# Two chunks of expert weights issued before the sample's tiles are done, and one chunk per expert loaded in two parts

## The chip, the cores and the metric

One core of one Trainium2 chip runs the whole program. The engines are TensorE (PE, its weight loads PEld), VectorE (DVE), ScalarE (ACT), GpSimd (POOL) and SyncE (SP, which here only issues DMAs); 16 DMA engines move the data between HBM and SBUF. The metric is the device time of one execution in microseconds. The kernel before took 2446.43 us, the median of 3 runs (2444.66 to 2447.69).

## The reference, cut to what matters

An encoder layer is applied to a prompt of 512 tokens and to a sample of 256 tokens with shared weights. A mixer (a state-space branch and a pooling branch, gated and added to `merged`) is projected by `w_o` and added to `x`. Then each of 16 experts picks its best tokens of either group (64 of the prompt, 32 of the sample) and runs a gated MLP on them in fp32:

```python
x = x + merged @ w_o
probs = softmax(rms_norm(x) @ w_router)
aff, idx = lax.top_k(probs.T, cap)                 # 16 experts, cap = seq / 8
xe = t[idx]
hid = silu(xe @ w_gate) * (xe @ w_up)              # 1024 -> 2816
ye = (hid @ w_down) * aff                          # 2816 -> 1024
x = x + zeros.at[idx].add(ye)
```

The expert weights are 16 x 3 x 1024 x 2816 words of four bytes, 553.6 MB of the 669.72 MB that are read. Each is used once.

## The kernel before, in words

The program has a mixer (to about 1036 us) and the experts' stage (from about 1049 us). Each engine runs its own program in the order in which it is written; semaphores join them, and nothing is planned at run time. SP's program is the order of the weight loads.

**The experts' weights as chunks.** The 22 tiles of 128 hidden units of an expert are cut into blocks of 8, 8 and 6. A block has six chunks: four with its gate and up weights (`gu` 0 to 3, a quarter of the 1024 inputs each) and two with its down weights (`dn`). `chunk(c)` gives the order in which TensorE uses them, 18 per expert, 288 in all. `load_part` (lines 168 to 178) issues the DMA of one chunk: 128 partitions, each with 16384, 12288 or 8192 contiguous bytes. Chunk c goes into slot c mod 10 of a ring of ten slots of 16 KB per partition, with one semaphore per slot, `s_raw[c % RAW]`, which a load raises by 16. TensorE waits for it in `loaded` (line 2416) before the chunk's first matmul. `load` (line 2186) makes SP wait until TensorE has used the chunk ten back before it issues the next one into that slot. `SLOT_ORDER` (line 69) says where in SBUF each slot lies.

**What lies in the slots before.** The ten slots overlap the mixer's tensors. The first three of them lie exactly over `h_hi` and `h_lo`, two tensors of [128, 8, 768] words that hold the high and the low part of the merged activations (a value is split into two parts so that three matmuls give its fp32 product; `three` lists them). `merged_high` (line 815, on ACT) writes slice i of `h_hi`, and `merged_low` (line 1624, on DVE) slice i of `h_lo`, for i = 0 to 7. `rows_out(t, k0, k1)` (line 1359) multiplies the 128 tokens of tile t by `w_o`; tiles 0 to 3 are the prompt's, tiles 4 and 5 the sample's (`NTP` is 4, `NT` is 6). It raises `s_o` by one per tile. So no slot among the first three is free before `s_o` is 6.

**SP around there.** In the mixer's program (lines 509 to 529) SP issues chunks 0 and 1 (into slots that do not overlap `h_hi` and `h_lo`), then per tile t a store of the residual `xa`, the load of the input tile t + 2, and for the prompt's tiles the store of the normed rows `h2`; the last thing is the store of the prompt's probabilities. In the experts' program (lines 2195 to 2210) it waits for `s_o` to be 6 and issues chunks 2 to 6, waits for the prompt's gathered rows to be turned and for the `xa` stores, issues 7 and 8, waits in `listed` for every `h2` and probability store and the lists, issues chunk 9 and two small loads, and then chunks 10 to 287 one by one through `load`.

**Beside the loads.** Per expert, POOL issues one indirect gather of 96 rows of `h2` into `xe` and one indirect scatter-add of 96 rows of `ye` into `xa`. At the end SP loads six tiles of `xa` back (line 2216) for the final norm.

Of the kernel before, what the change touches and what calls it, by code (L numbers as in the profile page):

```python
# [23 lines left out]
F32 = mybir.dt.float32  # L24
# [3 lines left out]
ALU = mybir.AluOpType  # L28
ACT = mybir.ActivationFunctionType
AX_X = mybir.AxisListType.X  # L30

P = 128
D = 1024
KD = D // P
SEQS = (512, 256)
T = sum(SEQS)
NT = T // P
NTP = SEQS[0] // P
# [18 lines left out]
E = 16  # L57
# [4 lines left out]
BLOCKS = (8, 8, 6)  # L62
NB = len(BLOCKS)
KS = 4
DOWN_AT = 4
PARTS = (KS + 2) * NB * E
EARLY_RAW = 3
HELD_RAW = 5
SLOT_ORDER = (4, 9, 0, 1, 2, 3, 8, 5, 7, 6)
RAW = 10  # L70
CW = DOWN_AT * D

RAW_END = (RAW - 1) * CW
# [31 lines left out]
def three(a_hi, a_lo, b_hi, b_lo):  # L105

    return (a_hi, b_hi), (a_hi, b_lo), (a_lo, b_hi)
# [39 lines left out]
def chunk(c):  # L147

    if c < KS:
        return "gu", 0, c  # L150
    b, j = divmod(c - KS, KS + 2)
    kind, i = (("gu", 0), ("dn", 0), ("gu", 1), ("gu", 2), ("dn", 1), ("gu", 3))[j]
    if b == NB * E - 1:
        kind, i = (("dn", 0), ("dn", 1))[j]
    return kind, b + (kind == "gu"), i
# [9 lines left out]
    return D * (DOWN_AT if i == 0 else n - DOWN_AT)  # L165


def load_part(sp, A, raw, s_raw, c):

    kind, b, i = chunk(c)  # L170
    e, own = divmod(b, NB)
    n = BLOCKS[own]
    at = 3 * sum(BLOCKS[:own]) * D + sum(columns(n, "gu", j) for j in range(KS if kind == "dn" else i))
    if kind == "dn":
        at += sum(columns(n, "dn", j) for j in range(i))
    w = columns(n, kind, i)
    src = A["w_e"][e:e + 1, at * P:(at + w) * P].rearrange("e (p n) -> p (e n)", p=P)
    sp.dma_start(raw[c % RAW][:, 0:w], src).then_inc(s_raw[c % RAW], 16)


def mixer(nc, block, signals, A, cst, acs, ys, us, gx, h2, xa, prob, idx, idx_p, held, e_raw, s_eraw):
# [4 lines left out]
    with ExitStack() as ctx:  # L186
        a = Alloc(nc, ctx, signals)
        ident, tri_f, tri_b, ones, neg_half = cst
        h_hi, h_lo, edge, pscale, nw, fo, raw, wx_hi, wx_lo = held
        with ExitStack() as scan:  # L190
            b = Alloc(nc, scan)
# [5 lines left out]
            with ExitStack() as first:  # L197
                e = Alloc(nc, first)
# [11 lines left out]
                v, r, ex, z, q, p, dt, dA, acum, tot = (e.sb(f"h_{n}", [P, NT, NH])  # L210
                                                        for n in ("v", "r", "e", "z", "q", "p", "dt", "dA", "acum", "tot"))
# [17 lines left out]
        with ExitStack() as proj:  # L229
            up_a = Alloc(nc, proj)  # L230
            gt = up_a.sb("g_tab", [P, 2, 3, T])
# [4 lines left out]
            for g in range(G - 2):  # L236
# [24 lines left out]
        wo_hi, wo_lo = ([w[:, 0], w[:, 1], *(t[:, k] for k in range(KD - 2))]  # L261
                        for w, t in ((wx_hi, wo_hi_t), (wx_lo, wo_lo_t)))
        xin, x2, hh = (rows_t[:, i * 2 * D:(i + 1) * 2 * D].rearrange("p (s n) -> p s n", s=2) for i in range(3))
        out_buf = (fo[:], yt[:].rearrange("p i n -> p (i n)"))
        pad = room[:, 0:2 * CONV_IN].rearrange("p (s n) -> p s n", s=2)
        th = room[:, 2 * CONV_IN:2 * CONV_IN + 2 * CONV_OUT].rearrange("p (s n) -> p s n", s=2)
# [25 lines left out]
        p_o = pp  # L292
# [7 lines left out]
        s_raw = a.sems("s_raw0", "s_raw1")  # L300
# [3 lines left out]
        s_yh, s_yl, s_yl7, s_ga, s_gb, s_mg, s_mh, s_ml = a.sems(  # L304
            "s_yh", "s_yl", "s_yl7", "s_ga", "s_gb", "s_mg", "s_mh", "s_ml")
# [17 lines left out]
        s_o, s_x2, s_sq2, s_rs2, s_h, s_t, s_ht, s_l, s_mx, s_nb, s_e, s_den, s_pr = a.sems(  # L323
            "r_o", "r_x2", "r_sq", "r_rs", "r_h", "r_t", "r_ht", "r_l", "r_mx", "r_nb", "r_e", "r_den", "r_prob")
# [14 lines left out]
        parts = ((0, SEQS[0]), (SEQS[0], T))  # L339
# [102 lines left out]
        def _(sp):  # L442
# [75 lines left out]
            for t in range(NT):  # L518
                if t == NT - 1:
                    sp.wait_ge(s_pr, 1)  # L520
                    sp.dma_start(probs_of(0, NTP), prob[:, 0:NTP]).then_inc(m_pr, 16)
                    break
                sp.wait_ge(s_x2, t + 1)
                sp.dma_start(xa[t * P:(t + 1) * P, :], x2[:, t % 2, :]).then_inc(s_xa[t % 2], 16)
                if t + 2 < NT:
                    sp.dma_start(xin[:, t % 2, :], A["x"][t + 2]).then_inc(s_x[t % 2], 16)
                if t < NTP:
                    sp.wait_ge(s_h, t + 1)
                    sp.dma_start(h2[t * P:(t + 1) * P, 0:D], hh[:, t % 2, :]).then_inc(s_h2[t % 2], 16)

        @block.gpsimd
        def _(pool):
# [137 lines left out]
        def _(act):  # L670
# [143 lines left out]

            def merged_high(i):
                act.wait_ge(s_mg, i + 1)
                act.activation(h_hi[:, i, :], gt[:, i % 2, 0, :], ACT.Copy).then_inc(s_mh, 1)

            def turned_y(gy, c):
                if gy is not None:  # L820
# [280 lines left out]
            t = NT - 1  # L1101
# [14 lines left out]
        def _(pe):  # L1116
# [241 lines left out]

            def rows_out(t, k0, k1):

                if k0 == 0:
                    pe.wait_ge(*((s_ga, KD - 1 + t) if t < 2 else (s_x2, t - 1)))
                for k in range(k0, k1):
                    pe.wait_ge(s_ml, k + 1)
                    pe.wait_ge(*((s_wl, ssm_weight(2 * KD + k) + 1) if k < 2 else (s_wol, k - 1)))
                    for n in range(2):
                        cols = slice(n * 512, (n + 1) * 512)
                        for i, (m, w) in enumerate(three(h_hi, h_lo, wo_hi, wo_lo)):
                            mm = pe.matmul(p_o[t % 2][:, cols], m[:, k, t * P:(t + 1) * P], w[k][:, cols],  # L1369
                                           start=(k == 0 and i == 0), stop=(k == KD - 1 and i == 2))  # L1370
                if k1 == KD:
                    mm.then_inc(s_o, 1)
# [88 lines left out]
            for lo, hi in parts:  # L1461
                for c in range(lo // P, hi // P):
                    mm = pe.matmul(p_bc[:, c * P:(c + 1) * P], rstd_x[:, c:c + 1].to_broadcast([P, P]), ident[:],
                                   start=True, stop=True)
                mm.then_inc(s_rows, 1)
            pe.wait_ge(s_wdn, 1)
            for c in range(NT):
                for k in range(KD):
                    mm = pe.matmul(p_dt[:, c, :], hT[:, k, c * P:(c + 1) * P], wdt[:, k, :],
                                   start=(k == 0), stop=(k == KD - 1))  # L1470
# [8 lines left out]
            for c in range(NT):  # L1479
                for t, w in ((p_f, tri_f), (p_b, tri_b), (p_tot, ones)):  # L1480
                    mm = pe.matmul(t[:, c, :], w[:], dA[:, c, :], start=True, stop=True)
            mm.then_inc(s_cum, 1)
            for c in range(NTP):
                for d, w in enumerate((tri_f, tri_b)):
                    mm = pe.matmul(p_T[d * G * H:(d + 1) * G * H, c * P:(c + 1) * P], dAd[:, d, c, :], w[:],
                                   start=True, stop=True)
# [3 lines left out]
            for c in range(NTP, NT):  # L1490
                for d, w in enumerate((tri_f, tri_b)):
                    mm = pe.matmul(p_T[d * G * H:(d + 1) * G * H, (c - NTP) * P:(c - NTP + 1) * P], dAd[:, d, c, :],
                                   w[:], start=True, stop=True)
# [10 lines left out]
        def _(dve):  # L1504
# [117 lines left out]
                    merged_low(i)  # L1622

            def merged_low(i):
                t_a = gt[:, i % 2, 0, :]
                dve.wait_ge(s_mh, i + 1)
                dve.tensor_tensor(h_lo[:, i, :], t_a, h_hi[:, i, :].bitcast(F32), ALU.subtract).then_inc(s_ml, 1)

            def masked_cb(gs, c):

# [383 lines left out]
            for i in range(len(shares) + 1):  # L2014
                if i < len(shares):
                    k, lo, hi = shares[i]
# [8 lines left out]
                if i:  # L2025
                    k, lo, hi = shares[i - 1]
# [76 lines left out]
def experts(nc, block, signals, cleared, mixed, prompted, picked, A, cst, raw, s_raw, h2, xa, idx, idx_p, outs):  # L2103

    with ExitStack() as ctx:
# [78 lines left out]
        @block.sync  # L2184
        def _(sp):
            def load(c):

                kind, b, i = chunk(c - RAW)
                if kind == "gu" and i == KS - 1:
                    sp.wait_ge(s_gu, GROUPS * (b + 1))  # L2190
                else:
                    sp.wait_ge(s_use, used(kind, b, i))
                load_part(sp, A, raw, s_raw, c)

            sp.wait_ge(s_o, NT)
            for c in range(2, 7):
                load_part(sp, A, raw, s_raw, c)
            sp.wait_ge(s_xt, 1)
            sp.wait_ge(s_pr, 2)
            for sem in s_xa:  # L2200
                sp.wait_ge(sem, 16 * NT // 2)
            for c in range(7, 9):
                load_part(sp, A, raw, s_raw, c)
            sp.wait_ge(s_xt, 2)
            listed(sp)
            load_part(sp, A, raw, s_raw, 9)
            sp.dma_start(nfin[:], A["norm_final"].partition_broadcast(P)).then_inc(f_n, 16)
            sp.dma_start(idx_o[:], idx[CAPS[0]:SLOTS, E - 1:E]).then_inc(f_io, 16)
            for c in range(RAW, PARTS):
                load(c)  # L2210
            for c in range(PARTS - RAW, PARTS - RAW + 2):
                kind, b, i = chunk(c)
                sp.wait_ge(*((s_gu, GROUPS * (b + 1)) if kind == "gu" else (s_use, used(kind, b, i))))
            sp.wait_ge(s_sc, 16 * (E - 1))
            for t in range(NT):
                sp.dma_start(xf[t], xa[t * P:(t + 1) * P, :]).then_inc(f_x[t], 16)
            for t in range(NT):
                out, row = (outs[0], t * P) if t < NTP else (outs[1], (t - NTP) * P)
                sp.wait_ge(f_o, t + 1)
                sp.dma_start(out[0, row:row + P, :], of[t]).then_inc(f_out, 16)  # L2220
            sp.wait_ge(f_out, 16 * NT)
# [190 lines left out]
        def _(pe):  # L2412
            def loaded(kind, b, i):

                c = CHUNK_OF[kind, b, i]
                pe.wait_ge(s_raw[c % RAW], 16 * (c // RAW + 1))
                return raw[c % RAW]

            def gate_up(b, i, groups=range(GROUPS)):
# [227 lines left out]
```

## Time and profile before

| | |
|---|---|
| median of 3 runs | 2446.43 us |
| profiled execution | 2446.22 us, span 2444.0 us |
| mean granted TensorE clock | 0.992 |
| PE busy | 2396.0 us (98%), 22095 matmuls |
| DVE busy | 1074.3 us (44%) |
| DMA | 707.00 MB, mean 289 GB/s |
| sync queue q1 | 627.34 MB, 63.2% of 16 engines' span |
| loads of `w_e` by line 178 | 288 |

Times are from the span's start. The page cuts the span into 40 slices of 61 us; its GB/s row shows when the DMA engines are in full use. The chain of waits is followed back from the last instruction: at each step it goes to what released the instruction, so a DMA stands in it with its whole time from issue to landing. Matmuls are pipelined and overlap in the records; the gap before a weight load is not all lost time. A DMA share of 1.00 means that all 16 engines had a packet all the time; packets that overlap on one engine can bring it a little over 1.

### The profile page before, as it was taken

The numbers are of one execution on the slowest core, as the hardware profiler recorded it, in microseconds if no ns is written. First come the engines' busy times: TensorE is split into PE (matmuls) and PEld (weight loads), VectorE is DVE, ScalarE is ACT, GpSimd is POOL, SyncE is SP. The second block draws the span as 40 slices with busy tenths as digits, with TensorE's granted clock in tenths as the row PEclk, the third lists the DMA queues.
The fourth block names the chain that finished last, engine by engine and source line by source line (L and its number), as shares of the span: only waits on it lengthen the run. The fifth ranks groups of instructions, "written<-read, shape, count | busy, mean of one in ns | idle before, by whom it ended". The sixth has DMA issues, their size and how long they took to land.

```text
span 2444.0 us, 49822 instructions
## 1 busy us (share of the span) xinstructions
PE 2396.0 (98%) x22095; PEld 1640.6 (67%) x22095; DVE 1074.3 (44%) x2029; ACT 514.6 (21%) x1059; POOL 306.4 (13%) x418
## 2 busy tenths in 40 slices
PE   9899999999999999999999999999999999999996
PEld 9798999899898888835655555555555444445453
DVE  6989889888987634412221221222122121212213
ACT  5445444444534412100000000000000000000001
POOL 0313332441341000000000000000000000000001
PEclk9899999999999999999999999999999999999998
DMA  5133334223335535399999999999999999999996
GB/s 183 56 126 98 98 106 126 89 95 126 109 118 209 205 138 222 126 404 415 408 420 408 415 409 419 414 409 420 408 417 410 420 415 408 420 408 417 419 411 246
DMA packets 88486, 707.00 MB, mean 289 GB/s; under 512 B 11632, under 2 KB 15856, under 8 KB 51408
## 3 DMA queue, kind: packets, MB, share of 16 engines
q1 hardware_dynamic: 64656, 627.34, 63.2%
q0 software_dynamic: 14272, 56.60, 7.5%
q10 hardware_dynamic: 9344, 19.88, 2.2%
q8 instruction: 174, 2.85, 0.5%
q14 instruction: 40, 0.33, 0.0%
HBM read 669.72 MB, written 34.06 MB: 288 GB/s over the span
## 4 chain that ended last, share of the span: by engine, by line
PE 80%; DMA 15%; DVE 3%; issue 1%; ACT 1%; POOL 0%; ACTq 0%; SPq 0%; POOLq 0%; DVEq 0%
PE p_gu L2438 29%; PE pp L1132 17%; DMA raw<-in_w_e 12%; PE p_y L2456 8%; PE pp L1340 6%; PE pp L1176 5%; PE p_y L2459 4%; PE pp L1369 2%; PE p_z L2459 2%; PE pdg L1227 2%; DMA raw_first<-in_w_e 1%; PE off_banks L1210 1%; DMA raw<-xa 1%; PE ptr L1194 1%; PE pp L1448 1%
## 5 line engine op out<-in xcount | busy, mean ns | idle before, releaser
L2438 PE MATMUL p_gu<-raw,xT 128*32 128x512 f32 (+1 forms) x8304 | 894.7, 558 | 5.3 <-DMA raw<-in_w_e 4.3
L2438 PEld LDWEIGHTS p_gu<-raw,xT 128*32 128x32 f32 x8304 | 384.1, 110 | 392.4 <-issue 280.7
L2334 DVE SCALAR_TENSOR_TENSOR tg<-tg,p_gu 128x256 f32<-128x256 f32 (+1 forms) x144 | 57.5, 399 | 1076.6 <-ACT tg L2298 1072.2
L2456 PE MATMUL p_y<-raw,hidT 128*32 128x384 f32 x3744 | 432.5, 486 | 0.0
L2298 ACT ACTIVATE tg<-p_gu 128x256 f32<-128x256 f32 (+1 forms) x144 | 52.9, 367 | 1276.0 <-PE p_gu L2438 1276.0
L2459 PE MATMUL p_y<-raw,hidT 128*32 128x256 f32 x1248 | 320.3, 379 | 0.0
L1132 PE MATMUL pp<-h_hi,wx_hi 128*128 128x256 f32 (+1 forms) x832 | 295.0, 355 | 0.5 <-ACT fo L710 0.5
L1132 PE MATMUL pp<-h_hi,wx_lo 128*128 128x256 f32 (+1 forms) x832 | 281.5, 338 | 0.0
L1132 PE MATMUL pp<-h_lo,wx_hi 128*128 128x256 f32 (+1 forms) x832 | 280.8, 337 | 0.0
L2459 PEld LDWEIGHTS p_y<-raw,hidT 128*32 128x32 f32 x1248 | 137.3, 110 | 87.5 <-issue 25.2
L2456 PEld LDWEIGHTS p_y<-raw,hidT 128*32 128x32 f32 x3744 | 146.3, 109 | 70.5 <-issue 45.1
L2459 PE MATMUL p_z<-raw,hidT 128*32 128x256 f32 x624 | 185.5, 379 | 0.0
L1132 PEld LDWEIGHTS pp<-h_hi,wx_lo 128*128 128x128 f32 x832 | 157.9, 190 | 17.8
L1132 PEld LDWEIGHTS pp<-h_hi,wx_hi 128*128 128x128 f32 x832 | 158.5, 190 | 16.1 <-ACT fo L710 0.7
L1132 PEld LDWEIGHTS pp<-h_lo,wx_hi 128*128 128x128 f32 x832 | 158.6, 191 | 15.2
L1565 DVE SCALAR_TENSOR_TENSOR room<-room,conv_tab 128x772 f32<-128x772 f32 x128 | 135.3, 1057 | 3.7 <-ACT room L737 1.1
L1508 DVE TENSOR_TENSOR wx_lo<-w_raw,wx_hi 128x1024 fp32r<-128x1024 f32 (+1 forms) x78 | 93.8, 1204 | 78.8 <-ACT wx_hi L676 78.7
L2246 POOL DMA_INDIRECT xa<-ye,idx_s x15 | 22.0, 1466 | 750.6 <-ACT ye L2306 750.6
L1176 PE MATMUL pp<-wz_hi,h_hi 128*128 128x256 f32 x384 | 109.6, 285 | 0.0
L1176 PE MATMUL pp<-wz_hi,h_lo 128*128 128x256 f32 x384 | 108.3, 282 | 0.0
L1176 PE MATMUL pp<-wz_lo,h_hi 128*128 128x256 f32 x384 | 108.1, 282 | 0.0
L676 ACT ACTIVATE wx_hi<-w_raw 128x1024 fp32r<-128x1024 f32 (+1 forms) x78 | 80.4, 1032 | 129.5 <-PE pp L1340 74.2
(283 smaller groups left out, 3322.1 us busy)
## 6 DMA issues: line engine op xcount, KB each, us to landing
raw<-in_w_e SPq DMA_DIRECT2D x185, 2048.0 KB, 34.4
raw<-in_w_e SPq DMA_DIRECT2D x58, 1536.0 KB, 34.6
raw_first<-in_w_e SPq DMA_DIRECT2D x23, 2048.0 KB, 35.8
w_raw<-in_w_x SPq DMA_DIRECT2D x48, 512.0 KB, 3.5
dec<-acs POOLq DMA_DIRECT2D x48, 512.0 KB, 4.8
raw<-in_w_e SPq DMA_DIRECT2D x16, 1024.0 KB, 35.4
w_raw<-in_w_g SPq DMA_DIRECT2D x24, 512.0 KB, 3.5
g_tab<-gx POOLq DMA_DIRECT2D x8, 1152.0 KB, 5.9
```

What stands on the lines that cost most here:

```text
L676: act.activation(unit(n, 0), raw[:, n % 2, 0:width(n)], ACT.Copy).then_inc(s_wh, 1)
L1132: mm = pe.matmul(pp[slot % 2][:, n0:n1], w[:, n % 2, k * P:(k + 1) * P], h[:, k, n0:n1], start=(k == 0 and i == 0), stop=(k == KD - 1 and ...
L1176: mm = pe.matmul(pp[j % 2][:, part * GW:(part + 1) * GW], h[:, k, c * P:(c + 1) * P], w[:, k // (KD // 2), cols], start=(k == 0 and i == 0 ...
L1227: mm = pe.matmul(pdg[:, h * HD:(h + 1) * HD], dec[:, c % DEC, 0, h, :], xtok[:, c, h * HD:(h + 1) * HD], start=True, stop=True)
L1340: mm = pe.matmul(pp[i % 2][:, n0:n1], w[:, half, k * P:(k + 1) * P], x[:, kk % 2, n0:n1], start=(kk == 0 and j == 0), stop=(kk == 2 * KD - ...
L1508: dve.tensor_tensor(unit(n, 1), raw[:, n % 2, 0:width(n)], unit(n, 0).bitcast(F32), ALU.subtract)\
L1565: ins = dve.scalar_tensor_tensor(out=u[:, j, :], in0=pad[:, j % 2, k:k + CONV_OUT], scalar=conv_tab[:, g, w0 + k:w0 + k + 1], in1=u[:, j, ...
L2298: act.activation(tg[:, r % 2, 0:w], p_gu[r % GROUPS][:, 0:w], ACT.Tanh, scale=0.5).then_inc(s_tg, 1)
L2334: dve.scalar_tensor_tensor(out=tg[:, r % 2, 0:w], in0=tg[:, r % 2, 0:w], scalar=1.0, in1=p[:, 0:w], op0=ALU.add, op1=ALU.mult).then_inc(s_ ...
L2438: mm = pe.matmul(p_gu[g][quad(q), 0:w], xT[:, e % 2, k * SLOTS + 32 * g:k * SLOTS + 32 * (g + 1)], slot[:, at:at + w], start=(k == 0), sto ...
L2456: pe.matmul(y_first[half][quad(g), :], hidden(g), w[:, half * 3 * P:(half + 1) * 3 * P], start=first, stop=last)
L2459: mm = pe.matmul(y_last[g], hidden(g), w[:, LAST_AT:D], start=first, stop=last)
```

## The change

Three things change.

1. Two more chunks (2 and 3) are issued in the mixer's program: when SP has issued the prompt's last `h2` store (t = 3), it waits for `s_o` to be 4 and issues them. The experts' program starts its first batch at chunk 4. For that, the prompt's and the sample's parts of the merged activations lie apart: the prompt's high part fills slot place 0, the prompt's low part place 2, and both parts of the sample place 1; `SLOT_ORDER` gives chunk 3 place 2 and chunk 4 place 1. `merged_high` and `merged_low` write a slice in two instructions (512 and 256 columns), and `rows_out` reads the parts by tile.
2. Once per expert, for the last `gu` chunk of the second block (4096 columns), `load_part` issues two DMAs: 3584 columns as before, and the last 512 columns from a new input `w_a` of shape [16 experts, 8, 17, 512], of which [8, 16, 512] is read. The outer dimension of that source is 8; the 17th row is padding, so that the two outer dimensions don't merge.
3. `landed` counts 32 instead of 16 for such a chunk in the semaphore values that TensorE waits for.

```diff
-EARLY_RAW = 3
+EARLY_RAW = 4
-SLOT_ORDER = (4, 9, 0, 1, 2, 3, 8, 5, 7, 6)
+SLOT_ORDER = (4, 9, 0, 2, 1, 3, 8, 5, 7, 6)
+APART = 512
+EIGHTHS = 8
...
+def in_two(c):
+    kind, b, i = chunk(c)
+    return kind == "gu" and i == KS - 1 and b % NB == 1
+
+def landed(c):
+    return 16 * sum(2 if in_two(before) else 1 for before in range(c % RAW, c + 1, RAW))
...
-    sp.dma_start(raw[c % RAW][:, 0:w], src).then_inc(s_raw[c % RAW], 16)
+    own = w - APART if in_two(c) else w
+    sp.dma_start(raw[c % RAW][:, 0:own], src[:, 0:own]).then_inc(s_raw[c % RAW], 16)
+    if in_two(c):
+        sp.dma_start(raw[c % RAW][:, own:w], A["w_a"][e, :, 0:P // EIGHTHS, :]).then_inc(s_raw[c % RAW], 16)
...
+        hi_all, lo_all = (t[:].rearrange("p k t -> p (k t)") for t in (h_hi, h_lo))
+        split = KD * SEQS[0]
+        m_hi = [t.rearrange("p (k t) -> p k t", k=KD) for t in (hi_all[:, 0:split], hi_all[:, split:KD * T])]
+        m_lo = [t.rearrange("p (k t) -> p k t", k=KD) for t in (lo_all[:, KD * T - split:KD * T], lo_all[:, 0:KD * T - split])]
...
+                if t == NTP - 1:
+                    sp.wait_ge(s_o, NTP)
+                    load_part(sp, A, e_raw, s_eraw, 2)
+                    load_part(sp, A, e_raw, s_eraw, 3)
...
-                act.activation(h_hi[:, i, :], gt[:, i % 2, 0, :], ACT.Copy).then_inc(s_mh, 1)
+                for m, (lo, hi) in zip(m_hi, parts):
+                    ins = act.activation(m[:, i, :], gt[:, i % 2, 0, lo:hi], ACT.Copy)
+                ins.then_inc(s_mh, 1)
...
+                own, row = (0, t * P) if t < NTP else (1, (t - NTP) * P)
-                        for i, (m, w) in enumerate(three(h_hi, h_lo, wo_hi, wo_lo)):
-                            mm = pe.matmul(p_o[t % 2][:, cols], m[:, k, t * P:(t + 1) * P], w[k][:, cols],
+                        for i, (m, w) in enumerate(three(m_hi[own], m_lo[own], wo_hi, wo_lo)):
+                            mm = pe.matmul(p_o[t % 2][:, cols], m[:, k, row:row + P], w[k][:, cols],
...
-                dve.tensor_tensor(h_lo[:, i, :], t_a, h_hi[:, i, :].bitcast(F32), ALU.subtract).then_inc(s_ml, 1)
+                for m, m_h, (lo, hi) in zip(m_lo, m_hi, parts):
+                    ins = dve.tensor_tensor(m[:, i, :], gt[:, i % 2, 0, lo:hi], m_h[:, i, :].bitcast(F32), ALU.subtract)
+                ins.then_inc(s_ml, 1)
...
             sp.wait_ge(s_o, NT)
-            for c in range(2, 7):
+            for c in range(4, 7):
                 load_part(sp, A, raw, s_raw, c)
...
-                pe.wait_ge(s_raw[c % RAW], 16 * (c // RAW + 1))
+                pe.wait_ge(s_raw[c % RAW], landed(c))
```

## Rows read from the trace of the kernel before

**Rows 1.** The page: busy us (share, instructions); GB/s in 40 slices.
```profile
PE 2396.0 (98%) x22095; PEld 1640.6 (67%) x22095; DVE 1074.3 (44%) x2029; ACT 514.6 (21%) x1059; POOL 306.4 (13%) x418
...
GB/s 183 56 126 98 98 106 126 89 95 126 109 118 209 205 138 222 126 404 415 408 420 408 415 409 419 414 409 420 408 417 410 420 415 408 420 408 417 419 411 246
```

**Rows 2.** The chain that ended last, by line.
```profile
by line: PE p_gu L2438 28.7%; PE pp L1132 17.4%; DMA raw<-in_w_e 11.5%; PE p_y L2456 7.7%; PE pp L1340 5.6%; PE pp L1176 5.0%; PE p_y L2459 3.6%; PE pp L1369 2.5%; PE p_z L2459 1.9%; PE pdg L1227 1.6%; DMA raw_first<-in_w_e 1.5%; PE off_ban
```

**Rows 3.** The same chain in order of time: start us, us, what.
```profile
950.65 21.87 PE pp L1369 x96
...
1036.75 10.94 DMA xe<-h,idx_p
...
1608.42 4.72 PE p_gu L2438 x44
...
1778.76 4.72 PE p_gu L2438 x44
...
2382.65 5.36 PE p_gu L2438 x48
2391.01 27.01 DMA raw<-xa
```

**Rows 4.** Waits of the weight loads: us in total, times, longest.
```profile
PEld p_gu L2438 <- DMA raw<-in_w_e: 10.4, 13, 1.5
```

**Rows 5.** Line 178, issue to landing, in windows 1100:1185 and 1865:1950.
```profile
DMA to landing us min/median/max: 21.1/27.0/28.6
...
DMA to landing us min/median/max: 33.0/38.5/42.2
```

**Rows 6.** Windows: us, busy us (x) per engine, PEclk, DMA share, GB/s.
```profile
2392.00:2396.00 4.00, 4.00 (x58) 2.22 (x54) 0.00 (x0) 0.00 (x0) 0.00 (x0) 1.00 0.99 396
2396.00:2400.00 4.00, 4.00 (x57) 2.08 (x52) 0.00 (x0) 0.00 (x0) 0.00 (x0) 1.00 0.74 312
...
2408.00:2418.00 10.00, 10.00 (x139) 6.28 (x133) 3.26 (x9) 2.15 (x5) 0.00 (x0) 1.00 0.50 204
```

**Rows 7.** DMA queues in 1400:2400: packets, MB, share of 16 engines.
```profile
q8 instruction: 88, 1.44, 0.6%
```

**Rows 8.** Windows as in rows 6: beside a gather, and none.
```profile
1541.00:1547.00 6.00, 6.00 (x85) 3.11 (x81) 0.00 (x0) 0.00 (x0) 0.00 (x0) 1.00 1.02 319
1549.00:1590.00 41.00, 41.00 (x454) 22.13 (x450) 8.02 (x19) 3.56 (x9) 1.46 (x1) 1.00 1.01 426
```

**Rows 9.** SyncE's issues in order of time, 985 to 1110.
```profile
1007.22 0.32 SPq L529 DMA_DIRECT2D h<-rows  x1
1019.57 0.32 SPq L524 DMA_DIRECT2D xa<-rows  x1
...
1030.75 38.87 SPq L178 DMA_DIRECT2D raw<-in_w_e  x8
```

**Rows 10.** Windows as in rows 6, around the start of the experts' loads.
```profile
1007.00:1020.00 13.00, 12.59 (x68) 10.34 (x67) 6.95 (x17) 1.97 (x10) 0.00 (x0) 1.00 0.16 62
...
1070.00:1100.00 30.00, 30.00 (x320) 12.73 (x316) 1.71 (x4) 0.77 (x2) 2.28 (x4) 1.00 1.01 390
```

**Rows 11.** Line 178, issue to landing of the two loads of window 1048.8:1049.6.
```profile
DMA to landing us min/median/max: 20.5/22.7/24.8
```

**Rows 12.** SyncE's own waits, 1020 to 1075.
```profile
SPq L2182 <- DMA h<-rows: 9.9, 1, 9.9
SPq L2182 <- DMA h<-prob: 9.4, 1, 9.4
```

**Rows 13.** Lines 817 and 1627, all eight outputs: ns min/median/max.
```profile
L817 ACT ACTIVATE h_hi<-g_tab x8: 845/846/847, 837.2 to 954.0; 128x768 fp32r<-128x768 f32 x8
...
L1627 DVE TENSOR_TENSOR h_lo<-g_tab,h_hi x8: 951/958/959, 838.1 to 955.0; 128x768 fp32r<-128x768 f32 x8
```

**Rows 14.** Timeline at the end: VectorE, and TensorE's last matmuls.
```profile
2422.90 1.28 DVE L2383 SCALAR_TENSOR_TENSOR raw<-raw,rstdf,nfin 128x1024 f32<-128x1024 f32 x1 [0.71 <-POOL rstdf L2275]
...
2423.61 0.38 PE L2459 MATMUL p_z<-raw,hidT 128*32 128x256 f32 x1
```

More of the change, by code:

```diff
@@ L1624, in merged_low @@
             def merged_low(i):
-                t_a = gt[:, i % 2, 0, :]
                 dve.wait_ge(s_mh, i + 1)
-                dve.tensor_tensor(h_lo[:, i, :], t_a, h_hi[:, i, :].bitcast(F32), ALU.subtract).then_inc(s_ml, 1)
+                for m, m_h, (lo, hi) in zip(m_lo, m_hi, parts):
+                    ins = dve.tensor_tensor(m[:, i, :], gt[:, i % 2, 0, lo:hi], m_h[:, i, :].bitcast(F32), ALU.subtract)
+                ins.then_inc(s_ml, 1)
             def masked_cb(gs, c):
@@ L2602 @@
     w_e = np.concatenate(parts, axis=1)
+    w_a = gu[..., BLOCKS[0]:BLOCKS[0] + BLOCKS[1], :].reshape(E, P, KS, -1)[:, :, KS - 1, -APART:]
+    w_a = np.pad(w_a.reshape(E, EIGHTHS, P // EIGHTHS, APART), ((0, 0), (0, 0), (0, 1), (0, 0)))
     tri = np.tri(P, dtype=np.float32)
@@ L2630 @@
         "w_e": w_e,
+        "w_a": w_a,
         "norm_final": w["norm_final_w"],
```

## The prediction

> **What bounds the kernel now.** I read the page's busy times first [rows 1]: TensorE (PE) is busy for 98% of the span, and from the 18th of 40 slices on the DMA engines stand at 9 tenths as well, at 404 to 420 GB/s. That second stretch is the experts' stage, and two limits lie close together in it. The chain of waits [rows 2] gives 28.7% to line 2438 and 11.5 + 1.5% to the loads of `w_e`, so both end something.
>
> The chain in order of time tells which one ends last, and where. The same piece of line 2438, the last chunk of a block, comes back once an expert: at 1608.42 and, two experts later, at 1778.76 [rows 3], so 170.34 / 2 = 85.17 us is TensorE's own pace. Its last one starts at 2382.65, seven experts on. That is 603.89 us where 7 x 85.17 = 596.19 would do, so 7.70 us are lost, all after 1778. The table of waits names the loads as releasers [rows 4]; its 10.4 us on the weight loads are gaps before them, which overlap running matmuls, so I take the 7.7 us of the shift.
>
> Why so late? The time from issue to landing of a chunk (median of an expert's chunks) rises steadily [rows 5]: 27.0 us around 1142, 38.5 around 1907, where it stops because TensorE waits and new issues come later. The queue falls behind by (38.5 - 27.0) = 11.5 us before it hurts. Over the 14.6 experts from 1142 to 2383 the loads fall behind by 11.5 + 7.7 = 19.2 us, or 1.3 us an expert.
>
> Which part falls behind is seen at the end [rows 6]. At 2392 the DMA share is 0.99, at 2396 0.74, and from 2408 to 2418 exactly 0.50 with 204 GB/s: half of the engines have nothing left while the other half still has some 10 to 20 us. The early half ends at about 2401 (between 0.99 and 0.50), the late half at about 2418 (a tile of `xa` issued at 2391.01 lands 27.01 us later [rows 3]): 17 us apart, 17 / 14.6 = 1.2 us an expert. So the late half loses 1.3 us an expert against TensorE, the early half 0.1, and a chunk counts as landed only with its slowest engine. A candidate for the cause is the instruction queue q8: 88 packets in 1000 us, 0.6% of 16 engines [rows 7], so 96 us, or 8.2 us an expert; on eight engines alone that would be 1.0 us an expert for each, near the 1.2.
>
> **The change, part by part.**
>
> First, the split chunk. A chunk of 2048 KB becomes 3584 columns as before and 512 columns (4 x 512 x 128 = 262 KB) with an outer dimension of 8. The row shows the rate of one engine: 426 GB/s / 16 = 26.6 GB/s in a quiet stretch [rows 8], so 16 KB take 0.62 us. If those 262 KB go over eight engines, each of the eight carries 32 KB instead of 16 KB (+0.62 us an expert) and each of the others none (-0.62 us). If the eight are the early half, the late half falls behind by 1.3 - 0.62 = 0.7 us an expert and the early half by 0.1 + 0.62 = 0.7: balanced.
>
> [...]
>
> Bounds for the split: it is 16 more issues on SP, about 0.32 us each [rows 9], on a queue that issues some 30 us ahead; nothing. Descriptors of 2 KB and writes into partitions that other engines fill may cost more. The nearest row is the gather, which also writes rows across engines [rows 8]: from 1541 to 1547 the rate is 319 instead of 426 GB/s, so 6 x (1 - 319/426) = 1.5 us of all engines for 0.40 MB (96 rows of 1040 words by the code, itself 0.94 us at 426). By that the split would cost up to 0.262 / 0.40 x 1.5 = 1.0 us an expert on every engine; the lower end is 0. A small step below zero is excluded, the bytes being the same. I take 0.2, since a plain load has no list to follow.
>
> Second, the early chunks. Chunks 2 and 3 now go out once the prompt's four tiles are done. SP issues the fourth `h2` store at 1007.22 and then has nothing until 1019.57, and the first of the eight loads of 1030.75 waits for all tiles [rows 9]. The DMA share from 1007 to 1020 is 0.16 [rows 10]: 4.19 MB at 426 GB/s are 9.8 us that fit in there. What SP has behind them is the `xa` store and the probabilities' store, from 1019.57 on; they would land by 1025, and the gather that needs the latter starts at 1036.75 [rows 3]. This costs nothing; if it did, that gather (10.94 us, on the chain) would move one for one, at most by 1 us by these times.
>
> The gain is that 9.8 us of work are out of the queue when the saturated stretch begins. Chunk 8 now lands at 1049.3 + 24.8 = 1074.1 [rows 11]; it would at 1064.3. Chunk 9 cannot follow at once: SP waits until about 1069.3 for ACT's stores of `h2` and of the probabilities (9.9 and 9.4 us [rows 12]), which share the engines with the loads and would end a little sooner. So 2 to 5.5 us of the 9.8 are idle, and the head start is 4 to 8 us; I take 6. From 1070 on the engines are full (1.01 [rows 10]) and the head start is kept. TensorE is not waiting for chunks here, so by itself it gives nothing before 1827.
>
> Third, the split tiles. `merged_high` and `merged_low` do two pieces where they did one, 8 times each. One piece of 768 columns takes ACT 846 and DVE 958 ns [rows 13], so the second piece costs between 0 and as much again; I take a fifth, 0.2 us on each, since only its fixed part is new. It lies beside TensorE's projection (line 1340) for outputs 0 to 6; behind the last one lie the first five of eight slices of two tiles of line 1369, 10/16 x 21.87 = 13.7 us [rows 3]. Nothing; uncovered it would be 0.4 us, at most 1.8. The matmuls read the same shapes.
>
> **The sum.** Room before a wait: 11.5 now, 11.5 + 6 = 17.5 then. Need over 14.6 experts: (0.7 + 0.2) x 14.6 = 13.1 us. It fits, so all 7.7 us go. At the end, the third norm holds DVE until 2424.18 while the last-but-one sums of TensorE are done by about 2423.8 [rows 14]; with the tiles landed earlier another 0.4 us go. The rest, from 2424 on, is DVE, stores and the scatter behind TensorE's last matmul and stays. Profiled execution: 2446.22 - 7.7 - 0.4 = 2438.1 us; it lies 0.2 us below the median of 2446.43, so I predict 2438. TensorE is then the bound to the end, so more is not to be had: the floor is 2437.
>
> **The rivals.**
> A, the forecast: 2438.
> B, only the head start works. The split gives nothing because bytes moved to another engine still go to the same partitions. [...] Against it: the late half is late by something that is not the load's bytes, as all engines have equal shares. Then the need stays 19.2, the room is 17.5, and 1.7 us stay: 2446.2 - 6.0 - 0.4 = 2440; with a head start of 4, 2442. [...]
> C, slower: the eight that get more are or become the last. If they are the late half, it falls behind by 1.3 + 0.62 = 1.9 an expert, 27.9 over the stage, minus 17.5 leaves 10.4 us of waits instead of 7.7: 2449. With the gather's price on top (1.0 each) it is 25: 2463. It is slower from (17.5 + 7.7) / 14.6 = 1.73 us an expert on. For it: no row says which half is late, and with the gather's price even the early half would need 1.7. [...]
> D, no effect: the head start is lost in the wait for ACT's stores and the split is neutral: 2446. Against it: the queue would have to be idle for all of 9.8 us, and it holds chunks until 1064.
>
> **How the numbers follow.** A 0.53, B 0.25, C 0.12, D 0.10. What a measurement of this kernel can tell from no change is about 0.2%, 4.9 us: faster means under 2441.5. A is faster, B in 0.15 of its 0.25, C slower in 0.11. Faster 0.68, same 0.21, slower 0.11. The range 2435.5 to 2446.5 holds A and B and half of D; C and what lies under the floor are left out, 0.17.
>
> **What the profile will show.** If right: SP issues two loads at about 1007.6; the DMA share from 1007 to 1020 is near 0.9; issue to landing is about 21 us in the expert around 1142 and stays under 37; no wait of weight loads on `w_e`; 85.17 us between experts to the end; the DMA share in the last 10 us is well off 0.50, both halves ending together; 16 loads of 256 KB. B would show the old slope in the landing times and a share of 0.50 again; C a steeper slope and waits that start before 1827. I am wrong if the gather at 1036 moves, if chunk 9 comes later than 1070, or if the landing times around 1142 stay at 27.

## The result, and the profile after

The changed kernel took 2475.42 us, the median of 5 runs (2471.16 to 2476.59), against 2446.59 us before. The ratio is 1.012 (95% interval 1.0109 to 1.0131): slower by 29 us where 8 us less were forecast. The profiled execution has a span of 2469.3 us.

The page: busy us, GB/s in 40 slices, the shares of the chain, as in [rows 1, 2].

```profile
PE 2397.1 (97%) x22095; PEld 1620.0 (66%) x22095; DVE 1074.7 (44%) x2037; ACT 515.1 (21%) x1067; POOL 306.1 (12%) x418
...
GB/s 182 55 124 114 91 102 131 95 89 107 128 127 230 177 139 215 262 374 402 418 400 415 410 406 399 410 412 400 411 416 400 407 401 410 399 406 411 403 392 182
...
PE 69%; DMA 27%; DVE 2%; issue 1%; ACT 1%; SPq 0%; POOL 0%; ACTq 0%; POOLq 0%; DVEq 0%
```

TensorE does the same work. The 16 DMA engines are still busy all the time (share 1.01 from 1100 to 2300, as before), yet the rate is lower, 407 GB/s there instead of 414: where [rows 1] alternate between 408 and 420, slices of 399 to 403 come back again and again. The waits say at which loads (total, times, longest), against 10.4 us of [rows 4]:

```profile
PEld p_gu L2466 <- DMA raw<-in_w_a: 20.9, 9, 4.8
PEld p_gu L2466 <- DMA raw<-in_w_e: 16.2, 13, 2.3
...
PEld p_gu L2466 <- DMA raw_first<-in_w_a: 3.6, 2, 2.2
```

The chain in order of time, a late stretch. Twice an expert TensorE had waited for a load before it started a chunk: once it is the new one, out for 37 us, and nine chunks later a whole one of `w_e`, out for 35. From 1960.67 to 2049.53 is one expert: 88.86 us instead of 85.17.

```profile
1923.47 37.16 DMA raw<-in_w_a
1960.67 5.36 PE p_gu L2466 x48
...
1968.67 34.99 DMA raw<-in_w_e
2003.71 5.36 PE p_gu L2466 x48
...
2012.08 37.41 DMA raw<-in_w_a
2049.53 5.36 PE p_gu L2466 x48
...
2100.87 37.66 DMA raw<-in_w_a
2138.58 5.36 PE p_gu L2466 x48
```

Two of the waits cost more than themselves. TensorE had stood still for 2.1 us before 1607.2 and for 4.4 us before 2406.6, and right behind each of these waits its granted clock is half of full speed for 3.4 us (0.50 in the clock records, from 1608.1 and from 2406.8), some 1.7 us of work lost each time. Other waits of some 2 us, such as the one before 1960.67, have no fall behind them. The first of the two (columns as in rows 6):

```profile
1602.00:1607.00 5.00, 3.12 (x44) 1.69 (x34) 0.00 (x0) 0.00 (x0) 0.00 (x0) 1.00 1.02 376
1607.00:1612.00 5.00, 4.80 (x32) 1.37 (x36) 1.28 (x3) 0.38 (x1) 0.00 (x0) 0.66 1.00 422
```

The early chunks did what was forecast. SP's issues, and the window of the two loads (columns as in rows 6), to be held against [rows 9, 10] (at this point this execution is 3.7 us earlier than the one before):

```profile
1003.55 0.32 SPq L549 DMA_DIRECT2D h<-rows  x1
1003.91 1.26 SPq L192 DMA_DIRECT2D raw<-in_w_e  x2
...
1027.08 34.16 SPq L192 DMA_DIRECT2D raw<-in_w_e  x6
1061.29 0.77 SPq L194 DMA_DIRECT2D raw<-in_w_a  x1
```

```profile
1003.00:1016.00 13.00, 12.59 (x67) 10.26 (x66) 6.95 (x17) 1.97 (x10) 0.00 (x0) 1.00 0.98 391
1157.00:1161.40 4.40, 4.40 (x59) 2.75 (x55) 0.00 (x0) 0.00 (x0) 1.13 (x1) 1.00 1.05 311
```

The second of these windows shows the damage. It is the stretch in which the 128 pieces of 2 KB of one `w_a` load are moved. The engines are never idle (1.05), but they move 311 GB/s instead of 426 [rows 8]. In the packet records a 12 KB packet, 460 ns elsewhere, takes 672 ns (median) and up to 736 in this window.

Which engines become late is seen in the 16 increments of each load's semaphore, that the trace holds one by one. For chunk 98 (us after the issue, sorted; worked out from these records):

| | increments of chunk 98 |
|---|---|
| before | 24.9 25.1 25.6 25.9 25.9 26.0 26.7 27.5, then 32.4 33.3 33.5 33.7 33.8 34.1 36.2 36.5 |
| after | 22.5 22.8, then 28.2 28.9 29.5 29.7 29.9 29.9 30.0 30.1 30.4 30.4 30.6 31.0, then 39.4 39.8 |

Before, eight engines were early and eight late. After, two are early, twelve in the middle, and two are 8.4 us behind the rest. Chunk 225, a split one, shows who carries the split part. Its semaphore has 25 increments: one at 1.4 us, alone and long before the others, and 24 that fit 16 engines for the first part and eight for the second. Two engines end at 7.6 and 8.2, and none follows them before 14.1: the early two carry nothing of it. At 35.8 and 36.0 the two late ones end, followed by two more at 37.9 and 38.0: these two carry it. The 18 increments between (14.1 to 25.4) are twelve engines, six of them with both parts. An engine of the late half that got more would be as late as the two, so the six are of the early half: this last step is inferred, since no record numbers the engines. So eight engines carry it, but they are not the early half: six early ones and two late ones.

### The profile page after: what moved, and what is told of

It is laid out like the page before. It is cut to its first block, busy times and chain, and to the rows that moved or that the text cites. A ratio compares the mean times of both kernels' runs of the same rounds, so it can differ in the third digit from the quotient of the medians.

```text
span 2469.3 us, 49854 instructions
## 1 busy us (share of the span) xinstructions
PE 2397.1 (97%) x22095; PEld 1620.0 (66%) x22095; DVE 1074.7 (44%) x2037; ACT 515.1 (21%) x1067; POOL 306.1 (12%) x418
## 4 chain that ended last, share of the span: by engine, by line
PE 69%; DMA 27%; DVE 2%; issue 1%; ACT 1%; SPq 0%; POOL 0%; ACTq 0%; POOLq 0%; DVEq 0%
PE p_gu L2466 21%; PE pp L1158 17%; DMA raw<-in_w_a 12%; DMA raw<-in_w_e 10%; PE p_y L2484 6%; PE pp L1366 5%; PE pp L1202 5%; DMA raw_first<-in_w_a 3%; PE pp L1396 2%; PE p_y L2487 2%; PE p_z L2487 2%; PE pdg L1253 2%; PE off_banks L1236 1%; PE ptr L1220 1%; PE pp L1475 1%
## 5 line engine op out<-in xcount | busy, mean ns | idle before, releaser
L2466 PE MATMUL p_gu<-raw,xT 128*32 128x512 f32 (+1 forms) x8304 | 872.6, 559 | 27.9 <-DMA raw<-in_w_a 16.6
L2466 PEld LDWEIGHTS p_gu<-raw,xT 128*32 128x32 f32 x8304 | 357.2, 110 | 445.3 <-issue 357.8
L2484 PEld LDWEIGHTS p_y<-raw,hidT 128*32 128x32 f32 x3744 | 153.1, 110 | 89.9 <-issue 63.7
L2487 PEld LDWEIGHTS p_y<-raw,hidT 128*32 128x32 f32 x1248 | 137.2, 110 | 63.3 <-issue 10.8
## 6 DMA issues: line engine op xcount, KB each, us to landing
raw<-in_w_e SPq DMA_DIRECT2D x172, 2048.0 KB, 36.5
```

The lines of the kernel that those rows point to most:

```text
L2466: mm = pe.matmul(p_gu[g][quad(q), 0:w], xT[:, e % 2, k * SLOTS + 32 * g:k * SLOTS + 32 * (g + 1)], slot[:, at:at + w], start=(k == 0), sto ...
L2484: pe.matmul(y_first[half][quad(g), :], hidden(g), w[:, half * 3 * P:(half + 1) * 3 * P], start=first, stop=last)
L2487: mm = pe.matmul(y_last[g], hidden(g), w[:, LAST_AT:D], start=first, stop=last)
```

## The experiments

All ratios are against the kernel before, timed beside each group.

**One part alone.** `early_only` turns the split off, `split_only` puts chunks 2 and 3 back behind `s_o` = 6.

```diff
-    return kind == "gu" and i == KS - 1 and b % NB == 1
+    return False
```

> The change without the split chunk: chunks 2 and 3 go out early, every chunk is one load on 16 engines. Theory S (the split is what costs; the early chunks give a head start of about 6 us): the loads' need stays 19.2 us against a room of 17.5, so 2438 to 2442 us, issue to landing around 1142 about 21 us, and the late half still falls behind by 1.3 us an expert. Rival E (the early chunks or the split slices cost, through the stores of the probabilities and of the residual or the gather): 2450 us or more.

> The change with chunks 2 and 3 issued late again, as before, but with the split chunk. Theory S: the changed kernel without its head start of about 6 us, so some 6 us slower than it: about 2481 us, and TensorE's first wait for a chunk comes an expert or two before 1548. Rival E: the split is harmless, 2440 to 2447 us.

Measured: `early_only` 2439.12 us, 0.9973 (0.9964 to 0.9983). `split_only` 2483.41 us, 1.0155 (1.0139 to 1.017); the first load in its chain is issued at 1313.73, two and a half experts before the first one in that of the changed kernel, at 1526, which is more than the one or two that were expected. Theory S holds for both times. In `early_only` the median from issue to landing around 1142 is 21.7 us, where the changed kernel has 23.6 and [rows 5] 27.0. Its waits, and its end, which is the old one [rows 6]:

```profile
PEld p_gu L2466 <- DMA raw<-in_w_e: 4.0, 5, 1.7
...
PEld p_gu L2466 <- DMA raw_first<-in_w_e: 1.1, 1, 1.1
```

```profile
2402.00:2412.00 10.00, 10.00 (x141) 6.33 (x137) 3.26 (x9) 2.08 (x5) 0.00 (x0) 1.00 0.50 205
```

So the head start is real and the late half is untouched. All the loss is the split load's. Why?

**All 16 engines.** `sixteenths` has `EIGHTHS = 16`. `halves` loads the columns as two loads of 64 partitions, each with an outer dimension of 16:

```diff
+        for h in range(2):
+            sp.dma_start(raw[c % RAW][h * P // 2:(h + 1) * P // 2, own:w], A["w_a"][e, 16 * h:16 * (h + 1), 0:P // 32, :])
```

> The change with an outer dimension of 16 instead of 8 for the 512 columns: same bytes, same 128 pieces of 2 KB, spread over all 16 engines. Theory X (what costs are the engines: eight of them write into partitions that the others fill, and two of the eight were late already): each engine writes its own rows, all equally, so the cost is at most 0.1 us an expert and the time is that of the early chunks alone, within 2 us: 2438 to 2443. Rival P (pieces of 2 KB disturb the 12 and 16 KB packets beside them wherever they go): 0.8 us an expert stay on every engine, 14.6 x 0.8 = 12 us more need, 2450 to 2455 us, and packets of 12 KB beside them take up to 0.69 us again.

> [...] Theory X, crossing part: packets beside them are prolonged as in the changed kernel (0.8 us an expert on every engine), without the two engines that run away: 2448 to 2455 us, all 16 landings within some 22 us of each other at the end. Rival K (only the unequal bytes cost, crossing is free): 2438 to 2443 us.

Measured: 2460.48 us, 1.0061 (1.0045 to 1.0076), and 2452.22 us, 1.0025 (1.0014 to 1.0036). A split chunk's semaphore has 32 increments in `sixteenths` and 48 in `halves`, 16 for each load. Theory X as I put it fell in `sixteenths`: with the new load on 16 engines, no two run away (the last increments of chunk 98 are 32.9 to 34.2), but all are disturbed. P fitted better and was short by 5 us. `halves` came out where theory X put its crossing part (2448 to 2455). That an engine writes its own rows in the one and crosses in the other is an assumption of the theory and not measured. The odd thing is that, with the same 128 pieces of 2 KB and an outer dimension of 16 in both, `halves` costs little more than half of what `sixteenths` does.

**Size, place and engines.** `same_source` reads the same 512 columns from `w_e` (`src[:, own:w]`). `wide_rows` keeps eight engines and puts the rows of `w_a` 16 KB apart. `double` and `quarter` change the number of columns apart (1024 on 16 engines, 256 on 8).

> The run with 16 engines again (sixteenths, 2460), but the 512 columns are read from the chunk's own rows in w_e: 128 pieces of 2 KB, each 16 KB apart in HBM instead of packed into 270 KB. Theory R (reading a packed small region is what slows all engines): packets beside them stay near 460, 535 and 611 ns, and the time is that of the early chunks alone, 2438 to 2443 us. Theory P (a piece of 2 KB disturbs wherever it is read from): 2455 to 2462 us and packets of 12 KB up to about 0.74 us again.

> The changed kernel with w_a's rows padded to 16 KB in HBM (a piece of 2 KB is read from each), still an outer dimension of 8. Theory R: the disturbance goes; what is left is the shift of 0.61 us onto eight engines, two of which were already late by 1.4 an expert: 2.0 x 14.6 = 29 us of need against 17.5, so about 2449 us (2445 to 2453), with two engines alone at the end. Theory P: as the changed kernel, 2470 to 2477 us.

> As sixteenths, with 1024 columns apart: 128 pieces of 4 KB, 524 KB an expert, packed. The run with 512 columns added 1.1 us an expert on the early engines and 1.6 on the late ones. Theory R, by bytes: twice that, the late engines at 1.5 + 3.2 = 4.7 us an expert, 69 us of need against 17.5: about 2488 us. Theory P, by pieces (the larger ones disturb no more, or less): 2450 to 2462 us.

> The changed kernel with 256 columns apart instead of 512: half the bytes, 128 pieces of 1 KB, eight engines. The late pair fell behind by 3.9 us an expert in the changed kernel, 2.4 of it new. Theory R, by bytes: 1.5 + 1.2 = 2.7 us, 39 us of need against 17.5: about 2459 us. Theory P, by pieces: only the shift halves, 1.5 + 0.3 + 1.8 = 3.6 us: about 2472 us.

Measured: `same_source` 2439.07 us, 0.9973 (0.9963 to 0.9982): 128 pieces of 2 KB cost nothing, P falls. `wide_rows` 2474.14, 1.0119 (1.0102 to 1.0136): packing isn't it either, R falls. `double` 2492.31, 1.0187 (1.017 to 1.0204), and `quarter` 2457.04, 1.0041 (1.0027 to 1.0055): what is paid grows with the bytes, as R had it (2488 and 2459), and not with the pieces.

The next four went after the place in HBM. `tail8` and `adjacent8` put the block into `w_e`, at the end of the expert's row and right behind the chunk; `wide16` is `wide_rows` on 16 engines; `far16` is `same_source` with the rows of expert (e + 8) mod 16, so it computes with wrong weights there.

> The changed kernel with the same packed block [8, 17, 512] not in an input of its own but at the end of the expert's row of w_e, some 15 MB behind the chunk. Theory F (what slows all engines is a second stream of reads at a place far from the chunk's, in HBM): still disturbed, 2470 to 2478 us. Theory T (the separate input is what costs): no disturbance, the shift alone, 2445 to 2453 us. Theory X (eight engines that write each other's rows, beside a second cause, packing): 2470 to 2478 us.

> The changed kernel with the same packed block [8, 17, 512] placed in w_e right behind the chunk's 3584 columns, so both loads read 2 MB that lie together, as a whole chunk does. Theory F and theory T: no packet beside it is prolonged, the shift alone is left: 2445 to 2453 us, two engines late at the end. Theory X: disturbed as before, 2470 to 2478 us.

> [...] Theory F and theory T: disturbed as sixteenths, 2457 to 2463 us. Theory X: neither packing nor crossing is left, 2437 to 2442 us.

> As same_source (2439), but the 512 columns are read from the same chunk of the expert eight further on (its weights are wrong for the last 512 columns of one chunk an expert; sizes and pieces are the same), 16 KB apart, on 16 engines. Theory F: packets beside it up to 0.7 us, 2455 to 2463 us. Theories T and X: 2437 to 2442 us.

Measured: 2473.31 (1.0099 to 1.0133), 2476.28 (1.0109 to 1.0143), 2459.49 (1.0045 to 1.0078) and 2440.16 us (0.9964 to 0.9984). No theory of the three got all four. F falls by `far16` and `adjacent8`, T by `tail8` and `adjacent8`, X by `wide16`, for which it had assumed that each of the 16 engines writes its own rows. But the split into two groups was now plain: every costly load had a source with an outer dimension, both harmless ones were plain 128 rows.

**The outer dimension alone.** `flat_rows` is `wide16` with the source as 128 plain rows, from an input of the same layout but for the row of padding after every eight.

```diff
-        sp.dma_start(raw[c % RAW][:, own:w], A["w_a"][e, :, 0:P // EIGHTHS, 0:APART]).then_inc(s_raw[c % RAW], 16)
+        sp.dma_start(raw[c % RAW][:, own:w], A["w_a"][e, :, 0:APART]).then_inc(s_raw[c % RAW], 16)
```

> wide16 (2459) with its source as 128 rows without an outer dimension: the same input, the same 16 KB from row to row, 128 pieces of 2 KB. Theory H (an outer dimension changes which engine writes which partitions, and those then write where others write): as same_source, 2437 to 2442 us, no packet of 12 KB over 0.5 us beside it. If 2455 us or more, the separate input costs after all and H falls.

Measured: 2439.96 us, 0.9976 (0.9967 to 0.9986), 19.5 us less than `wide16`. Windows of one split load in each, 16 engines both, `wide16` first:

```profile
1157.60:1162.00 4.40, 4.40 (x54) 2.63 (x47) 0.00 (x0) 0.00 (x0) 1.54 (x1) 1.00 1.05 328
```

```profile
1158.60:1161.90 3.30, 3.30 (x36) 1.86 (x32) 0.00 (x0) 0.08 (x1) 1.54 (x1) 1.00 1.02 416
```

The bytes, pieces, number of engines (32 increments in both) and distances are the same; 328 against 416 GB/s comes with the outer dimension.

**Which partitions.** Theory H says that with an outer dimension other engines write a partition than in a plain load. No record names the engine or the partitions of a packet, so it can be tested only by its effect: does the cost depend on the partitions that such a load covers? `middle` and `low` (1024 columns apart, `w_a` with an outer dimension of 32, of which a load takes 16) differ in that, 32 to 95 against 0 to 63, and with it in the two plain loads of `w_e` beside it; `middle_part` and `low_part` leave those plain loads away, and split from the second expert on only. That the middle ones would be harmless and the low ones half disturbed was my assumption on who writes what.

From the middle ones to the low ones:

```diff
-        sp.dma_start(raw[c % RAW][32:96, own:w], A["w_a"][e, 8:24, 0:P // EIGHTHS, :]).then_inc(s_raw[c % RAW], 16)
+        sp.dma_start(raw[c % RAW][0:64, own:w], A["w_a"][e, 0:16, 0:P // EIGHTHS, :]).then_inc(s_raw[c % RAW], 16)
```

> 1024 columns apart. Partitions 32 to 95 of them come by one load with an outer dimension of 16 (4 partitions an engine), partitions 0 to 31 and 96 to 127 by two plain loads of 32 partitions. [...] So 8 to 12 us faster than low; with harmless plain loads 2437 to 2443 us.

> As middle, but the load with the outer dimension covers partitions 0 to 63 and the plain ones 64 to 95 and 96 to 127. [...] A rival without ports (any outer dimension costs, whatever it covers): middle and low the same within 3 us, both 2450 us or more.

> middle without its two plain loads, from the second expert on: the last 1024 columns of that chunk are loaded for partitions 32 to 95 alone and left out for the other 64, 262 KB an expert less. Theory H: no packet beside the load is prolonged (12 KB stays under 0.5 us), every engine has 0.3 to 0.6 us less to do an expert, 2436 to 2439 us. Rival O (an outer dimension costs as such): 12 KB packets at 0.65 us or more beside it, 2442 us or more.

> The same with partitions 0 to 63 loaded and 64 to 127 left out. Theory H: half of the 262 KB goes through other engines than usual; by the 21 us between low and middle that is 1.4 us an expert, less the 0.6 not loaded: (1.3 - 0.6 + 1.4) x 14.6 = 31 us of need against 17.5, so about 2450 us (2442 to 2455), 12 KB packets over 0.65 us beside it. Rival O: the same time as middle_part within 2 us.

Measured: `middle` 2464.07 us (1.0055 to 1.0088), `low` 2485.3 (1.0135 to 1.0169): the sign is right, the 21 us are twice the 8 to 12 that were expected, and `middle` is not clean. The 8 to 12 were worked out from the assumption on who writes what, which no run shows. `middle_part` 2436.51 us, 0.9959 (0.9945 to 0.9973), `low_part` 2449.66 us, 1.0025 (1.0012 to 1.0037), times as expected (2436 to 2439, about 2450). The two windows, `middle_part` first:

```profile
1159.80:1162.40 2.60, 2.60 (x28) 1.40 (x24) 0.09 (x1) 0.20 (x1) 1.54 (x1) 1.00 1.01 414
```

```profile
1158.70:1162.00 3.30, 3.30 (x37) 1.77 (x32) 1.00 (x2) 1.08 (x3) 1.34 (x1) 1.00 1.05 324
```

An outer dimension of 16, 16 increments and 64 pieces of 4 KB each time; only the partitions differ, and one goes at 414 GB/s, the other at 324. Rival O falls. So it is not the outer dimension as such; it depends on the partitions that the load covers. That one engine then writes where another writes would fit both, but that is theory H and not measured. All of them together, by the packets that start in the windows (2.6 to 4.4 us long) of the first split load after 1150:

| | the load apart: outer dimension, partitions, engines by its increments | 12 KB packets beside it, median ns | GB/s |
|---|---|---|---|
| `same_source`, `flat_rows` | none, all 128, 16 engines | 468, 465 | 421, 416 |
| `middle_part` | 16, 32 to 95, 16 engines | 465 | 414 |
| `low_part` | 16, 0 to 63, 16 engines | 622 | 324 |
| `halves` | 16, 0 to 63 and 64 to 127, 16 engines each | 572 | 346 |
| `sixteenths`, `wide16` | 16, all 128, 16 engines | 656, 649 | 328, 328 |
| the change | 8, all 128, 8 engines | 672 | 311 |

The increments give the price in a second way. From chunk 26 to chunk 98, four experts, the 16 increments of a load grow later by this much an expert on average (worked out from the semaphore records; `low` and `double` wait already by then, so theirs are a little low):

| | KB an expert in loads with an outer dimension | us an expert |
|---|---|---|
| `early_only`, `flat_rows` | 0 | 0.8, 0.8 |
| `quarter` | 131 | 1.4 |
| `halves` | 262, as two loads | 1.3 |
| `sixteenths`, `wide16`, the change | 262 | 2.0, 1.8, 1.9 |
| `double` | 524 | 3.1 |
| `middle` | 262, and 262 in two plain loads of 32 partitions | 2.2 |
| `low` | 262, and 262 in two plain loads of 32 partitions | 2.7 |

For one load that covers all 128 partitions it is the bytes that count: over `early_only` it is 0.6 us for 131 KB, 1.1 to 1.2 for 262 and 2.3 for 524, so 0.4 to 0.5 us for each 100 KB. `halves` pays 0.5 us for its 262 KB, 0.2 for each 100. `low_part` has 1.2 against the 0.2 of `middle_part`, 1.0 us for 262 KB. `middle` is near `sixteenths`, although its load with an outer dimension covers the partitions that cost `middle_part` nothing; no run has a plain load of 32 partitions by itself, so whether its two are the cause is not shown.

## Why the prediction was wrong

**Right.** The bound and the head start. The 7.7 us were a little short: the piece at 1608.42 starts eleven weight loads further into its chunk than the one at 2382.65, and from the same place of the chunk it is 775.24 us where 9 x 85.17 = 766.53 would do, 8.7 us. That moves the sum by less than 0.1 us an expert. The head start was taken as 6 us (4 to 8); the landing median fell by 27.0 - 21.7 = 5.3 us in `early_only`, whose time is 2439.12 beside 2445.5 before, inside the 2438 to 2442 that this part alone was worth. SP's order, the share between 1003 and 1016 (0.98) and chunk 9 (at 1060.91, not after 1070) came as described. The gather was not moved: 10.64 us at 1033.08, beside 10.94 at 1036.75 [rows 3]. The split tiles stayed small: ACT's 16 pieces 7.5 us in all, DVE's 8.2, beside 6.8 and 7.7 by [rows 13]. SP's issue of the new load takes 0.62 us, not 0.32; the chain has SP at 0%.

**Wrong: the price of the split load.** "A small step below zero is excluded [...] I take 0.2, since a plain load has no list to follow." The upper end beside it, 1.0 us an expert from the gather's window [rows 8], was the nearest row, and it was near: the early pair, which carries nothing of `w_a`, paid about 0.9 (it lost (22.5 - 21.3) / 4 = 0.3 an expert although 0.61 was taken off it), an engine of the twelve 0.8 to 1.4 (they lost 1.7 to 2.0, of which 1.5 less 0.61 were due to the late ones, 0.61 to the early ones). In `sixteenths` the last increment went from 21.8 (chunk 26) to 34.2 (chunk 98), 3.1 us an expert, where `early_only` has 1.5 (23.3 to 29.3). But 1.0 in place of 0.2 would not have been enough: (0.7 + 1.0) x 14.6 = 24.8 us of need leave 7.3 above the room of 17.5, some 2445.

**Wrong: the eight engines.** That the load goes over eight engines was an assumption with no row behind it, and the 0.62 us that it was to move rest on it. The runs bear out the number: 25 increments in the changed kernel, one alone and 24 for 16 and eight engines. The sum also needed "the eight are the early half", which the prediction put behind an "if" and then used. They are six early and two late ones, by the increments of chunk 225. Those two lost (39.8 - 24.3) / 4 = 3.9 us an expert: 1.5 as in `early_only`, 0.61 of shift, and 1.8 of disturbance, nearly twice the upper end. The chunk is as late as its latest engine, so two engines of sixteen set the time, and the relief of the other six late ones is worth nothing. With 3.9 the prediction's own sum gives the result: need 3.9 x 14.6 = 57 us, less the room of 17.5 leaves 39 us of waits above the floor of 2437, that is 2476. Measured: 2475.42. The 3.9 is read from the changed kernel, so this tests the form of the sum and not the forecast. In the trace the waits come to 37.8 us: from the second block of the first expert to that of the last it is 1314.84 us, where `middle_part`, which never waits there, takes 1277.06. The sum holds elsewhere too: `halves` at 2.2 gives 2452 (measured 2452.22), `quarter` at 2.8 gives 2460 (2457.04), `sixteenths` at 3.1 gives 2465 (2460.48); `low` at 4.0 and `double` at 4.4 came out 7 and 8 us above theirs.

**The rivals.** The result is rival C with a larger price, which had 0.12 and an end of 2463, outside the range: it took the late half with the gather's price on top, 1.3 + 0.62 + 1.0 = 2.9 an expert, but not a late engine at 3.9. Its decision point, 1.73 us an expert, holds: `halves` at 2.2 (21.5 to 30.1) is slower than before, `early_only` at 1.5 is faster. B held that bytes moved to another engine still go to the same partitions, but let that cancel only the relief; the windows show that the whole chunks beside the load are slowed as well, 12 KB packets from 460 to 672 ns. Whether it is writes across engines that slow them, no record shows, neither here nor for the gather. Its 319 GB/s [rows 8] should all the same have set the price.

The forecast would probably have failed with the right eight engines too. In the changed kernel the load with an outer dimension cost 1.9 - 0.8 = 1.1 us an expert on the average of all 16, to move 0.61. No run has the other eight, so this is an estimate.

**Open.** Why half of the engines falls behind by 1.5 us an expert at all (the instruction queue was only argued, and since the records name no engine it could not be checked that its packets sit on the late half). What the two plain loads of 32 partitions cost in `middle` was not measured alone: 2464 against the 2437 of `middle_part` leaves up to 28 us for them and their bytes. `low` lost 21 us to `middle`, where `low_part` lost 13 to `middle_part`. Its latest engine grew by 4.0 us an expert instead of 3.3, about 11 us over the stage. Much of the rest may be the clock: from 1500 us to the last matmul the granted clock of `low` is half of full speed for 24 us in all, that of `middle` for 7, which is some 8 us of work more lost. No run separates the two. Why the partitions 0 to 63 cost what 32 to 95 don't is not shown either: no record names the engine or the partitions of a packet. Nor is it shown why the two late engines were disturbed by 1.8 us and the others by about 1.

The version to keep is `early_only`: 2439.12 us, 0.27% under the kernel before. It still waits in its last four experts: 2377.11 - 2032.19 = 344.92 us where 4 x 85.17 = 340.68 would do, 4.2 us.

## What to carry to other kernels

When the DMA engines are the bound, ask of each load not only how many engines carry it but what it does to the transfers beside it, and look at their packets. Here a plain load of 128 partitions did nothing to them (421 and 416 GB/s), and every load with an outer dimension whose window stands in the table, but the one of partitions 32 to 95, slowed them (311 to 346). A piece of data that is complete with its last engine is as late as that engine (39.8 us for chunk 98 after, where 14 of the 16 have 31.0 or less); look at the 16 increments before shifting bytes. And where two ends of a price are known, the nearest measured row is the estimate, not the wish beside it.

## What the runs showed of the hardware

- While a load of 262 KB with an outer dimension of 8 or 16 and all 128 partitions is moved (the change, `sixteenths`, `wide16`), the 16 engines make 311 to 328 GB/s at a share of 1.05 to 1.07; with the same bytes as 128 plain rows (`same_source`, `flat_rows`) 421 and 416. 12 KB packets beside it take 649 to 672 ns instead of 465 to 468. Over an expert it costs 0.4 to 0.5 us, averaged over the 16 engines, for each 100 KB (`quarter`, `sixteenths`, `wide16`, the change, `double`).
- With an outer dimension of 16 and 64 partitions it depends on which: 414 GB/s and 465 ns for 32 to 95 (`middle_part`, 2436.51 us), 324 GB/s and 622 ns for 0 to 63 (`low_part`, 2449.66).
- Pieces of 2 KB cost nothing by themselves (`same_source` 2439.07, `early_only` 2439.12), nor does reading them from far away (`far16` 2440.16).
- A load with an outer dimension of 8 ran on eight engines: a split chunk has 25 increments in the changed kernel, and 32 in `sixteenths`. Which eight, no record says; two of them belonged to the late half.
- In the changed kernel TensorE's granted clock was half of full speed for 3.4 us right behind two of its waits (0.66 on the mean from 1607 to 1612).
